# Four of five weight blocks of the mixer's feature projections as three products of rounded parts

**Trace summary.** One profiled execution on the slowest core, in us unless ns is written; L12 is line 12 of the kernel. 1 busy time (PEld: TensorE's weight loads), 2 busy tenths in 40 slices (PEclk: granted clock), 3 DMA queues, 4 the chain that ended last, 5 costly groups with the idle time before them and its releaser, 6 DMA issues.

```text
span 1520.6 us, 28468 instructions
## 1 busy us (share of the span) xinstructions
PE 1481.7 (97%) x10916; PEld 1048.9 (69%) x10916; DVE 751.1 (49%) x1259; ACT 560.6 (37%) x917; POOL 133.1 (9%) x116
## 2 busy tenths in 40 slices
PE   8999999999999999999999999999999999999997
PEld 7999978767598799998897855774444444444442
DVE  5555437464574665554699967662222212121223
ACT  5333253143442443333646575132222222222221
POOL 3200010100000000000388400000000000000000
PEclk9999999999999999999999999999999999999999
DMA  9955475210644486544855532569999977988995
GB/s 326 318 170 181 149 270 178 100 57 1 232 169 157 136 304 204 196 138 166 293 203 175 183 116 91 181 252 403 347 410 413 391 297 293 377 314 322 399 362 206
DMA packets 154462, 360.42 MB, mean 237 GB/s; under 512 B 12687, under 2 KB 59999, under 8 KB 147808
## 3 DMA queue, kind: packets, MB, share of 16 engines
q1 hardware_dynamic: 150704, 352.48, 63.5%
q0 software_dynamic: 1792, 3.09, 0.7%
q10 hardware_dynamic: 1840, 3.17, 0.6%
HBM read 583.04 MB, written 2.16 MB: 385 GB/s over the span
## 4 chain that ended last, share of the span: by engine, by line
PE 85%; DVE 5%; ACT 4%; DMA 4%; issue 1%; SPq 1%; ACTq 0%; DVEq 0%
PE bank L703 15%; PE bank L3248 13%; PE bank L662 8%; PE bank L3276 7%; PE bank L2350 6%; PE bank L1115 5%; PE bank L3177 4%; PE bank L3157 4%; PE bank L1936 3%; PE bank L1953 3%; PE bank L2335 2%; DMA ring<-in_w_exp_down 2%; PE bank L1432 2%; PE bank L683 2%; ACT arena L2882 1%; PE bank L1126 1%
## 5 line engine op out<-in xcount | busy, mean ns | idle before, releaser
L776 DVE TENSOR_TENSOR w_low<-ring,w_high 128x2048 fp32r<-128x2048 f32 x60 | 137.4, 2292 | 77.9 <-ACT w_high L741 77.7
L741 ACT ACTIVATE w_high<-ring 128x2048 fp32r<-128x2048 f32 x60 | 114.6, 1913 | 64.1 <-PE bank L662 59.2
L3276 PE MATMUL bank<-ring,arena 128*32 128x512 f32 x768 | 116.5, 593 | 1.4 <-DMA ring<-in_w_exp_down 0.6
L3276 PE MATMUL bank<-arena 128*32 128x512 f32 x256 | 115.8, 593 | 0.0
L3248 PE MATMUL bank<-ring,xT 128*32 128x512 f32 x768 | 113.5, 592 | 2.1 <-DMA ring<-in_w_exp_gu 1.3
L3248 PE MATMUL bank<-ring,xn 128*32 128x512 f32 x768 | 112.9, 592 | 2.1 <-DVE xn L3472 1.3
L3248 PE MATMUL bank<-arena,xT 128*32 128x512 f32 x256 | 113.1, 592 | 0.0
L3248 PE MATMUL bank<-arena,xn 128*32 128x512 f32 x256 | 112.5, 592 | 0.0
L3478 DVE SCALAR_TENSOR_TENSOR arena<-bank,arena 128x256 f32<-128x256 f32 x32 | 15.5, 484 | 196.3 <-ACT arena L3550 196.3
L2575 DVE SCALAR_TENSOR_TENSOR bank<-arena,sm,bank 128x256 f32<-128x256 f32 x232 | 91.1, 478 | 0.0
L2268 POOL TENSOR_TENSOR ring_low<-ring,ring_tail 128x2048 fp32r<-128x2048 f32 x19 | 87.6, 4627 | 30.8 <-ACT ring_tail L610 30.8
(11 more groups left out here) (642 smaller groups left out, 3105.5 us busy)
## 6 DMA issues: line engine op xcount, KB each, us to landing
ring<-in_w_exp_gu SPq DMA_DIRECT2D x256, 512.0 KB
ring<-in_w_exp_gu SPq DMA_DIRECT2D x66, 1024.0 KB, 6.0
ring<-in_w_exp_down SPq DMA_DIRECT2D x128, 512.0 KB
arena<-in_w_exp_gu SPq DMA_DIRECT2D x128, 512.0 KB
ring<-in_w_exp_down SPq DMA_DIRECT2D x33, 1024.0 KB, 9.1
arena<-in_w_exp_down SPq DMA_DIRECT2D x64, 512.0 KB
ring<-in_w_in SPq DMA_DIRECT2D x42, 768.0 KB, 6.1
ring<-in_ffn_w_gate SPq DMA_DIRECT2D x21, 1024.0 KB, 6.5
```

The lines of the kernel that those rows point to most:

```text
L741: ac.eng.activation(high[:], raw_piece(s, p), ACT.Copy).then_inc(high_set[p], 1)
L776: v.eng.tensor_tensor(low[:], raw_piece((base + a) % NS, p), high[:].bitcast(F32), ALU.subtract).then_inc(low_set[p], 1)
L3276: ins = mm(ps[6 + n][r, :], hidT[:, j, r], down_of(g, i)[:, j, n * 512:(n + 1) * 512], start=j == 0, stop=j == 1, skip_group_check=True)
```

**Old kernel.**

| what | us |
|---|---|
| median of 3 runs (lowest to highest) | 1522.8 (1522.34 to 1523.23) |
| the profiled execution's own time | 1522.28 |
| its span | 1520.6 |
| PE busy in the span | 1481.7 (97%) |
| DVE busy | 751.1 (49%) |
| ACT busy | 560.6 (37%) |
| POOL busy | 133.1 (9%) |

**Computes.**

```
def hybrid_mixer(u, w_in, ...):
    proj = u @ w_in
    fq, fk, fv, ff, gq, gk, gv, gz, gb, ga = jnp.split(proj, SPLIT_POINTS, axis=-1)
    fox = forgetting_attention(fq, fk, fv, ff + fox_f_bias)
    qkv = causal_conv_silu(jnp.concatenate([gq, gk, gv], axis=-1), gdn_conv_w)   # 4 taps
    cq, ck, cv = jnp.split(qkv, (GDN_WIDTH, 2 * GDN_WIDTH), axis=-1)
    q, k = l2_norm(cq), l2_norm(ck)
    o = gated_delta_rule_chunked(q, k, cv, g, beta)
    ...
```

**Patch.** Blocks 2 to 5 (gk, gv, fq, fk) are cut; block 1 (gq) keeps its float32 products. For each of the eight halves ScalarE rounds the weights into a free tail of a ring buffer. VectorE subtracts for the first two halves and GpSimd for the other six, in place over the weights. The input xT is cut too: ScalarE writes `x_high`, VectorE the rest. Each half is then 48 products of parts in place of 16 float32 products. The places of the rounded halves are three tails, used again in turn (`CUT_PLACES`): ScalarE waits for the products of the half that was there before. The convolution's sums are held in the PSUM bank that the gates use later, and only the last tap writes to SBUF. Squares for the norms read the PSUM bank, and some small tiles (`nF`, `grouped`) move into the arena, since `x_high` lies over `xn`. The transposes of q go after all projections, followed by a quarter of the value products.

```
+        x_rest = ring_tail[1][:].rearrange("p (c s) -> p c s", c=DC)
+        CUT_BLOCKS, CUT_PLACES = (1, 2, 3, 4), (2, 3, 0, 2, 3, 2, 3, 2)
...
# GpSimd, before its scalings
+            for half in cut_halves[2:]:
+                eng.wait_ge(half_high, half.number)
+                step(eng.tensor_tensor(half.low, half.cut(wide[half.block % NS], half.k),
+                                       half.high.bitcast(F32), ALU.subtract), pool_set)
...
# TensorE
+            def cut_features(half):
+                b = to_act.fill()
+                high, low = pe_half(pe, half)
+                for k in range(2):
+                    at = slice(k * P, (k + 1) * P)
+                    for c in range(DC):
+                        for i, (w, x) in enumerate(PAIRS):
+                            ins = mm(ps[b][:, k * S:(k + 1) * S], (high, low)[w][:, c, at],
+                                     (x_high, x_rest)[x][:, c, :], start=c == i == 0,
+                                     stop=c == DC - 1 and i == 2, skip_group_check=True)
+                ins.then_inc(act_full, 1)
+                half.left_by = act_full, to_act.n
...
-            w = wide[pe.slot()]
-            features(w, 0)
+            pe.slot()
+            pe.cuts += 1
+            wait(x_low_set, 1)
+            cut_features(cut_halves[0])
             wait(gates_set, LOGS)
...
-            features(w, 2)
+            cut_features(cut_halves[1])
             wait(gates_set, CUM)
...
             conv_to_tokens(0)
-            w = wide[pe.slot()]
-            features(w, 0)
-            features(w, 2)
+            pe.slot()
+            cut_features(cut_halves[2])
+            cut_features(cut_halves[3])
             conv_to_tokens(1)
-            w = wide[pe.slot()]
-            features(w, 0)
+            pe.slot()
+            cut_features(cut_halves[4])
             conv_to_tokens(2)
-            features(w, 2)
-            w = wide[pe.slot()]
-            features(w, 0)
+            cut_features(cut_halves[5])
+            pe.slot()
+            cut_features(cut_halves[6])
+            cut_features(cut_halves[7])
             wait(qk_scaled, 1)
             heads_to_features(qkv[:, :, 4:8, :])
             heads_to_features(kb)
-            features(w, 2)
             heads_to_features(qkv[:, :, 0:4, :])
+            values = wide[pe.slot()]
+            tokens(values, 0, 0, 2)
             wait(qkT_set, OF_K)
             key_products(kbT)
-            values = wide[pe.slot()]
-            tokens(values, 0)
+            tokens(values, 0, 2, DC)
...
# VectorE
+            partial = view(ps[GATE_BANK], 0, (2, S))
...
-                            ins = ts(conv[:, c, :], qkvP[:, c, 0:S], cw[:, 0, c:c + 1], None,
+                            ins = ts(partial[:, k, :], qkvP[:, c, 0:S], cw[:, 0, c:c + 1], None,
                                      ALU.mult)
...
+                            dst = conv[:, c, :] if i == 3 else partial[:, k, :]
+                            ins = e.scalar_tensor_tensor(dst, qkvP[:, c, i:i + S],
+                                                         cw[:, i, c:c + 1], partial[:, k, :],
                                                          ALU.mult, ALU.add)
...
+            do(tt(x_rest, xT[:], x_high[:].bitcast(F32), ALU.subtract), x_low_set)
...
+            vec_half(v, cut_halves[0])
             convolve(0)
...
+            vec_half(v, cut_halves[1])
             convolve(1)
...
# ScalarE
+            f(x_high[:], xT[:], ACT.Copy).then_inc(x_high_set, 1)
+            act_half(a, cut_halves[0])
...
             padded(0)
+            act_half(a, cut_halves[1])
             padded(1)
+            act_half(a, cut_halves[2])
...
             padded(2)
+            act_half(a, cut_halves[3])
             conv_part(0)
             padded(3)
+            act_half(a, cut_halves[4])
...
             padded(5)
+            act_half(a, cut_halves[5])
             conv_part(2)
...
+            fox_part(fqT, 0, FD ** -0.5)
+            act_half(a, cut_halves[6])
             wait(squares_set, OF_QK)
...
+            fox_part(fqT, 2, FD ** -0.5)
+            act_half(a, cut_halves[7])
```

More of the change, by code:

```diff
@@ L572, in program @@
     half_high, half_low = sem("half_block_high_set"), sem("half_block_low_set")
-    halves = []
+    halves, lows = [], []
     def by_columns(x, k):
@@ L587, in program, with __init__ @@
     class Half:
-        def __init__(self, block, cut, k, place, before=None):
-            self.block, self.cut, self.k = block, cut, k
+        def __init__(self, block, cut, k, place, before=None, low_by=None):
+            self.block, self.cut, self.k, self.low_by = block, cut, k, low_by
             self.high = high_half(place, cut)
@@ L597, in __init__ @@
             self.number = len(halves)
+            if low_by is None:
+                lows.append(self)
+                self.low_by = half_low, len(lows)
     def pe_half(pe, half):
-        pe.eng.wait_ge(half_low, half.number)
+        pe.eng.wait_ge(*half.low_by)
         return half.high, half.low
@@ L1005, in mixer @@
         dec, e = carve(e, T, GH, P)
+        assert e == 14372 + T * GH * P
+        qd_rows = view(arena, e, (T * GH * P,))
         qd, e = carve(e, T, GH, P)
@@ L1040, in mixer @@
         oss, orr = small(370, T, GH), small(378, T, GH)
-        nF = [xn[r:r + FH, 0, 512:512 + S] for r in (0, FD)]
+        nF = [arena[r:r + FH, 14372 + 512:14372 + 512 + S] for r in (0, FD)]
         ident_chunk = small(402, CH)
         chunk_rows = [slice(CH * n, CH * (n + 1)) for n in range(2)]
-        grouped, same_column = xn[:, 0, 0:S], small(386, 16)
+        grouped, same_column = qd_rows[:, 0:S], small(386, 16)
+        x_rest = ring_tail[1][:].rearrange("p (c s) -> p c s", c=DC)
+        CUT_BLOCKS, CUT_PLACES = (1, 2, 3, 4), (2, 3, 0, 2, 3, 2, 3, 2)
+        cut_halves = []
         conv_step = sem("mixer_conv_step")
@@ L1054, in mixer @@
         EXPS, DECAYS, CHUNK_DECAYS = 1, 2, 3
+        x_low_set = sem("mixer_x_low_set")
         padded_set, conv_set = sem("conv_in_set"), sem("short_conv_set")
@@ L1059, in mixer @@
         pool_set, gz_set = sem("gpsimd_scaled"), sem("gz_silu_set")
-        OF_QD, OF_KEYS, OF_GZ = T, 3 * T, 4 * T
+        POOL_CUTS = 6
+        OF_QD, OF_KEYS, OF_GZ = POOL_CUTS + T, POOL_CUTS + 3 * T, POOL_CUTS + 4 * T
         qkT_set, fox_set = sem("gdn_features_set"), sem("fox_qk_set")
@@ L1118, in features @@
                 if f:
+                    release.append((act_full, to_act.n))
+            def cut_features(half):
[10 more added lines that the diff above has]
+                half.left_by = act_full, to_act.n
+                if half.k:
                     release.append((act_full, to_act.n))
@@ L1216, in fox_to_features @@
                 ins.then_inc(act_full, 1)
+            places = {}
+            for i, place in enumerate(CUT_PLACES):
+                block = pe.block + 1 + CUT_BLOCKS[i // 2]
+                places[place] = Half(block, by_columns, i % 2, ring_tail[place],
+                                     places.get(place), (pool_set, i - 1) if i >= 2 else None)
+                cut_halves.append(places[place])
             w = wide[pe.slot()]
@@ L1461, in vec_part @@
             v.feed()
+            v.ask()
             mine = Banks(e, vec_full, vec_free, VEC_BANKS)
             done = [0]
+            partial = view(ps[GATE_BANK], 0, (2, S))
             def convolve(pair):
@@ L1467, in convolve @@
                 for i in range(4):
-                    for c in (2 * pair, 2 * pair + 1):
+                    for k, c in enumerate((2 * pair, 2 * pair + 1)):
+                        if done[0] > 1:
+                            wait(conv_step, done[0] - 1)
                         if i == 0:
-                            ins = ts(conv[:, c, :], qkvP[:, c, 0:S], cw[:, 0, c:c + 1], None,
+                            ins = ts(partial[:, k, :], qkvP[:, c, 0:S], cw[:, 0, c:c + 1], None,
                                      ALU.mult)
                         else:
-                            wait(conv_step, done[0] - 1)
-                            ins = e.scalar_tensor_tensor(conv[:, c, :], qkvP[:, c, i:i + S],
-                                                         cw[:, i, c:c + 1], conv[:, c, :],
+                            dst = conv[:, c, :] if i == 3 else partial[:, k, :]
+                            ins = e.scalar_tensor_tensor(dst, qkvP[:, c, i:i + S],
+                                                         cw[:, i, c:c + 1], partial[:, k, :],
                                                          ALU.mult, ALU.add)
@@ L1485, in rows @@
                     b = mine.take()
-                    do(cp(qkv[:, t, first:first + 4, :], view(ps[b], 0, (4, P))), vec_free)
-                do(tt(scratch, qkv[:, :, first:first + 4, :], qkv[:, :, first:first + 4, :],
-                      ALU.mult))
+                    do(cp(qkv[:, t, first:first + 4, :], view(ps[b], 0, (4, P))))
```

(20 more changed lines are left out.)

**Predicted.** TensorE was taken to set the pace where the change acts. Eight cut halves give 9.4 us, less 1.8 of waiting, so 7.6 us: 1522.8 - 7.6 = 1515.2 us, range 1511.8 to 1519.8.

**Outcome.** The edit hardly moved the run time (+0.40%).

The changed kernel took 1529.02 us (median of 5 runs, 1527.19 to 1530.6), the one before 1522.80 us (5 runs, 1522.30 to 1523.23). The ratio is 1.0040, with a 95% interval of 1.0029 to 1.0052: slower by 6.2 us, where 7.6 us less were forecast. The profiled execution has a span of 1526.2 us against 1520.6.

The account below looks back on a forecast made before the run.

Parts of the forecast that it names:

- eight cut halves: Projections on TensorE: each half falls from 6.91 to 5.73 us, giving 9.4 us, all on the path.
- The last two halves: Halves 6 and 7, rounded only after halves 4 and 5 free their places: 1 us of waiting each, less than 2 in all.
- VectorE, ScalarE and GpSimd have room there: Projection stretch, 255 to 270 us: added rounding and subtractions fit on other engines; GpSimd's six take 27.8 us, less than TensorE's halves.
- The convolution's sums in PSUM: Convolution between the projections: holding its sums in PSUM was counted as nothing.
- GpSimd and VectorE slow each other: Rival at the subtractions: each takes twice 4.6 us, last half ends near 294, not 290; 1526 us; slower by over 0.2%: 0.05.

**Why the prediction was wrong.**

The main cause of the 6.2 us: while GpSimd subtracts one weight half (4.5 us), VectorE's instructions with two operands in SBUF stand still until it is done. Two tiny instructions on the modulation columns, 0.19 and 0.17 us long when free, were caught by two subtractions in a row and took 3.52 and 4.47 us. Behind them in VectorE's order stood the copy that frees a PSUM bank, and TensorE stood 7.60 us for that bank. With only these columns moved behind GpSimd's work the kernel took 1520.12 us in place of 1529.02; with the columns in place but one operand of each in PSUM, 1522.85 us.

The Trainium skill, page "SBUF — State Buffer", section "SBUF: two separate sides", states this: VectorE and GpSimd share a pair of ports, and whichever of the two starts first, a GpSimd instruction that reads SBUF or a VectorE one with two SBUF inputs, holds it to its end. This case's trace agrees both ways: the 0.17 us instruction that took 4.47, and GpSimd's first subtraction, which started 0.07 us after one of VectorE's and took 6.68 us in place of 4.6.

Point by point:

- TensorE was taken to set the pace, and eight cut halves to give 9.4 us. The gain was right in mechanism and near in size: a cut half took 5.77 us where 5.73 were forecast, so it was 8 x (6.91 - 5.77) = 9.1 us. In a run in which GpSimd subtracted only 16 of 256 columns, with as many products, the mixer was 196.31 - 189.30 = 7.0 us shorter than before the change, from the first float32 half to the memory stage.
- The last two halves, half 6 and half 7, were to cost less than 2 us of waiting. Nearly right: TensorE stood 2.26 us between 276 and 291 us, most of it (1.71 us) for the last half. GpSimd's last subtraction took 5.37 us, since VectorE's scaling of queries and keys, with two operands in SBUF, had begun 0.3 us before it.
- "VectorE, ScalarE and GpSimd have room there": six subtractions on GpSimd were to cost its own time and nothing on VectorE. This is the step that failed. Room was counted as idle time of each engine by itself. VectorE was busy 11.31 of the 14 us from 242 to 256 us before; with the change it shows 13.47, of which about 7.6 us (3.33 + 4.30 in the two columns instructions) are waiting that the profile counts as busy, and TensorE's 7.60 us hung on them.
- The convolution's sums in PSUM were counted as nothing. They were worth 6.6 us: by its own length a multiply-add gains nothing there (0.48 us in both places), but it keeps one operand out of SBUF. With the sums put back into SBUF the kernel took 1535.65 us, 6.6 us more than with the change.
- "GpSimd and VectorE slow each other", with 1526 us as the time, was the strongest way to the other side. It named the right pair of engines, but that it lies only 3.0 us under the measured time is luck, since its mechanism was another: it let GpSimd's subtractions take twice as long, while four of the six stayed at 4.5 to 4.6 us and VectorE was held. It also took 290 us for the end of the last float32 half, which ended at 291.81 us before the change. A chance of 0.05 was given to the outcome that came, slower by over 0.2%.
- Two terms were missing. TensorE waits 1.86 us for the first silu, also with the columns moved. By the trace ScalarE's rounding of a half (1.9 us), put between the gates' exponentials and this silu, is enough to make that wait, but no run took the rounding out; about 0.8 us of the wait is again GpSimd's hold, on a scaling of 8 columns ahead of those exponentials (1.00 us in place of 0.17), and with GpSimd's subtractions cut to 16 columns the wait was 1.03 us. And in the long gap the granted clock fell to 0.50, the 1.2 GHz level, from 248.8 to 258 us: 96 products took 12.82 us, against 11.52 with the columns moved and the clock at 1.00, and four transposes 1.11 in place of 0.43 (eight took 0.87 before).

The sum of what was measured, from the float32 start to the memory stage: -9.1 for the products, +12.2 of standing between 214 and 300 us (7.60, 1.86, 2.26 and 0.5 of small waits), +2.0 for the clock (1.30 + 0.68), in all +5.1 of the 5.94 us; 0.8 us are spread over pieces too small to name. With the columns moved the kernel ended at 0.9981 of before (0.9972 to 0.9991), 2.6 us under 1522.67: without the catch the change pays, but the waits for the silu and for the last two halves (1.86 + 2.27 us) take nearly half of the products' 9.1. The mixer's stretch was 196.31 - 192.25 = 4.06 us shorter there; where the other 1.5 us of the whole time went was not followed.

**What to carry to other kernels.**

Before work goes to GpSimd, list every VectorE instruction that may run beside it and look at where its operands lie; those with two in SBUF, and scalings from SBUF to SBUF, can each last almost as long as GpSimd's whole instruction, even on 8 elements a partition (4.47 us beside a subtraction of 4.49). Move them out of the stretch, or put one operand in PSUM; and look not at what the held instruction is for but at what stands behind it in VectorE's order, here a copy that frees a bank. An instruction in the profile that is many times longer than the same line elsewhere, and ends together with an instruction of another engine, is probably waiting, though it counts as busy.

**What the runs showed of the hardware that was not expected.**

A VectorE scaling with only one SBUF input was held too when its output was in SBUF as well: the line that negates 8 columns took 1.00 us with the change (239.58 to 240.58, GpSimd's subtraction ended at 240.54) and 0.17 us in the run in which GpSimd subtracted only 16 of 256 columns. The page "VectorE: DVE Perf Modes" of the Trainium skill, section "Mode 2×_2P — use both read ports for one tensor", says that a scaling with its tensor in SBUF can use both read ports for that one tensor, which would fit; the trace shows the hold, not the mode. A copy from SBUF to PSUM was not held (0.20 us inside a subtraction, in the run with one operand of the columns in PSUM), nor, with the change, was a reciprocal from SBUF to SBUF of 16 columns (0.25 us at 279.75 us, inside the subtraction from 278.06 to 282.67). Why the reciprocal was let through and the scaling right behind it was not (2.65 us from 280.04, in place of 0.17) stays open.
